# Gates of a gated delta rule layer as seven block products, and the first convolution step on ScalarE

### Which function is being tuned?

```python
def gated_deltanet(h, w_in, conv_w, a_log, dt_bias, o_norm_g, w_out):
    proj = h @ w_in
    qkv, gate, a_raw, b_raw = jnp.split(proj, [3072, 4096, 4104], axis=-1)
    qkv = jax.nn.silu(causal_dwconv(qkv, conv_w))        # 4 taps
    q, k, v = jnp.split(qkv, [1024, 2048], axis=-1)
    g = -jnp.exp(a_log) * jax.nn.softplus(a_raw + dt_bias)
    beta = jax.nn.sigmoid(b_raw)
    ...                                                  # chunked scan gives o
    o = rmsnorm_2(o, o_norm_g) * jax.nn.silu(gate)
    return o @ w_out
```

### What does the change do?

The gate's product of 512 tokens x 1024 features x 1024 columns is cut into two halves along each of the three, and made of seven block products in place of eight, with sums of weight blocks and of token blocks made beforehand by VectorE. Each product p takes two units of weights, and each unit 12 matmuls: 14 units in place of 8. The same table `SEVEN` already serves the kernel's last stage. The sums of token blocks are made while the q, k, v units run (`row_sum`), as are the first two sums of weights; ScalarE and VectorE split the sums into `hi` and `lo`. The products are put together in `m.gate` by copies (ScalarE) and additions (VectorE). The gate's units have three pairs of weight buffers. The first tap of the convolution becomes a scaled copy by ScalarE. The load of one slab of output weights is put after the gate, and the next stage uses other banks.

```diff
-    NQ = QKV + 8
+    NQ = QKV + DOWNS
+    PLACES = ((0, 0), (1, 0), (0, 1), None, (0, 0), (1, 1), (1, 0))
+    SUM_OF = (None, None, 3, 1, 7, 5, None)
...
+    def held_by(q):
+        return q - NB if q < QKV else None if q == QKV else q - 3
...
-        stream(sp, m, I, S_GOUT, S_GOUT + 2, lambda s: (w_lo, 4 * (s - S_GIN + 1) - AHEAD))
+        stream(sp, m, I, S_GOUT + 1, S_GOUT + 2, lambda s: (w_lo, 4 * (s - S_GIN + 1) - AHEAD))
+        stream(sp, m, I, S_GOUT, S_GOUT + 1, lambda s: (used, NQ))
...
         for q in range(QKV, NQ):
-            n, i = divmod(q - QKV, 4)
...
+            p, j = divmod(q - QKV, 2)
+            hi, lo = buffer_of(q)
+            rows = rows_of(p)
             pe.wait_ge(w_lo, q + 1 - AHEAD)
-            for t in range(TT):
...
+            if j == 0:
+                if p < 2:
+                    pe.wait_ge(conv, 3 * (QKV - 6 + 2 * p))
+                else:
+                    pe.wait_ge(*((gate_copied, 2), (gate_added, 2), (gate_copied, 4), (gate_copied, 6), (gate_added, 4))[p - 2])
+                if p in (2, 3, 4, 6):
+                    pe.wait_ge(row_lo, {3: 1, 2: 2, 4: 3, 6: 4}[p])
+            for t in range(2):
+                tok = slice(t * P, (t + 1) * P)
                 for k in range(2):
...
+                    for n, (x, y) in enumerate(((rows[0], hi), (rows[0], lo), (rows[1], hi))):
+                        mm = pe.matmul(bank[:, bank_of(p, t), :], x[:, 2 * j + k, tok], y[:, k, :], ...
+            mm.then_inc(used, 1)
...
     def vector(dve):
...
+        row_sums = ((f3, a11, a21, ALU.subtract), (f4, l11, l21, ALU.subtract), (f3, f3, f4, ALU.add),
+                    (f2, a22, f3, ALU.subtract), (f2, f2, l22, ALU.add),
+                    (f1, f2, a11, ALU.add), (f1, f1, l11, ALU.add),
+                    (f4, a12, f2, ALU.subtract), (f4, f4, l12, ALU.add))
...
         for u in range(QKV):
...
-            dve.wait_ge(used, u + 1)
-            if u >= 2:
-
-                dve.wait_ge(stored, u - 1)
...
-            dve.tensor_scalar(a, x, tap(CONV_W - 1), None, ALU.mult).then_inc(conv, 1)
+            dve.wait_ge(tapped, u + 1)
             for d in range(1, CONV_W):
-                dve.wait_ge(conv, 4 * u + d)
+                if d > 1:
+                    dve.wait_ge(conv, 3 * u + d - 1)
                 dve.scalar_tensor_tensor(out=a[:, d:], in0=x[:, :T - d], ...).then_inc(conv, 1)
                 if d == 1 and u + NB >= AHEAD + NB:
                     rest(u + NB)
-        for q in range(QKV + NB, NQ):
-            rest(q)
+            if 8 <= u < 8 + len(row_sums):
+                row_sum(u - 8)
+            if u in (18, 19):
+                weight_sum(u - 18)
+            if u == 20:
+                rest_rows(3, 1)
+        g = QKV
+        rest(g + 2)
+        weight_sum(2)
+        rest(g + 3)
+        weight_sum(3)
+        rest_rows(2, 2)
+        rest(g + 4)
+        rest(g + 5)
+        add(1)
+        rest_rows(4, 3)
+        rest(g + 6)
+        weight_sum(4)
+        weight_sum(5)
+        rest(g + 7)
+        weight_sum(6)
+        rest_rows(6, 4)
+        rest(g + 8)
+        weight_sum(7)
+        rest(g + 9)
+        rest(g + 10)
+        rest(g + 11)
+        add(4)
+        rest(g + 12)
+        rest(g + 13)
+        add(5)
 
     def scalar(act):
...
         for u in range(QKV):
             if u + NB >= AHEAD + NB:
                 leading(u + NB)
...
                 act.activation(tm[:, 3], tm[:, 2], ACT.Ln, bias=m.ones[:, 0:1]).then_inc(act_step, 1)
-            act.wait_ge(conv, 4 * u + 4)
+            if u == 20:
+                leading_rows(3, 1)
+            act.wait_ge(used, u + 1)
             if u >= 2:
                 act.wait_ge(stored, u - 1)
+            at = V_CONV + (CONV_W - 1) * QKV + u
+            act.activation(acc[:, u % 2, :], bank[:, u % 8, :], ACT.Copy, scale=m.vecs[:, at:at + 1]).then_inc(tapped, 1)
+            if u == QKV - 1:
+                leading_rows(2, 2)
+                leading(QKV + 2)
+            act.wait_ge(conv, 3 * u + 3)
             act.activation(sig[:, u % 2, :], acc[:, u % 2, :], ACT.Sigmoid).then_inc(sig_ready, 1)
...
+        g = QKV
+        leading(g + 3)
+        copy(0)
...
+        leading(g + 13)
+        copy(6)
...
 def gdn_pairs(nc, m, I):
...
-        return (2 if n < 2 else 6) + n % 2
+        return (2 if 2 <= n < 4 else 6) + n % 2
...
-        pe.wait_ge(rows.gate_out, TT + 2)
         turn(0)
         turn(1)
+        pe.wait_ge(rows.gate_added, 6)
+        turn(2)
+        turn(3)
+        pe.wait_ge(rows.gate_copied, 8)
```

More of the change, by code:

```diff
@@ L2484, in gdn_project @@
     partial = m.small("rate_parts", [P, T], 4 * KB)
-    NQ = QKV + 8
+    NQ = QKV + DOWNS
+    third = [m.scratch(f"gdn_w_{n}2", [P, KD * P], 40 + 4 * i, F32R) for i, n in enumerate(("hi", "lo"))]
+    s3 = [m.scratch(f"gate_rows_{n}", [P, 4, T // 2], 32 + 4 * i, F32R) for i, n in enumerate(("hi", "lo"))]
+    f3, f1, f2, f4 = [m.gate[:, 2 * a:2 * a + 2, c * COLS:(c + 1) * COLS].rearrange("p t (r n) -> p t r n", n=T // 2)
+                      for a in range(2) for c in range(2)]
+    PLACES = ((0, 0), (1, 0), (0, 1), None, (0, 0), (1, 1), (1, 0))
+    SUM_OF = (None, None, 3, 1, 7, 5, None)
     w_in = m.sem("w_rates_in")
@@ L2489, in gdn_project @@
     used = m.sem("gdn_w_used")
-    gate_ready = m.sem("gdn_gate_ready")
+    gate_copied, gate_added = m.sem("gate_sum_copied"), m.sem("gate_sum_added")
+    row_step, row_hi, row_lo = m.sem("gate_row_step"), m.sem("gate_row_hi"), m.sem("gate_row_lo")
+    weight_sums = m.sem("gate_weight_sums")
+    tapped = m.sem("gdn_conv_tapped")
     zeroed, fold_ready, parts_ready, parts_out, folded, rates_out = [
@@ L2496, in gdn_project, with quads, row_place, rows_of @@
     stored = m.sem("gdn_conv_stored")
-    gate_out = m.sem("gdn_gate_out")
     g_set, beta_set = m.sem("g_log_set"), m.sem("beta_set")
     m.gdn_rows = Shared()
-    m.gdn_rows.stored, m.gdn_rows.gate_out, m.gdn_rows.g_set, m.gdn_rows.beta_set, m.gdn_rows.act_step = stored, gate_out, g_set, beta_set, act_step
+    m.gdn_rows.stored, m.gdn_rows.gate_copied, m.gdn_rows.gate_added, m.gdn_rows.g_set, m.gdn_rows.beta_set, m.gdn_rows.act_step = stored, gate_copied, gate_added, g_set, beta_set, act_step
+    def quads(v):
+        return v.rearrange("p (a b) n -> p a b n", a=2)
+    def row_place(at):
+        f, half = at
+        return [x[:, 4 * f:4 * f + 4, half * (T // 2):(half + 1) * (T // 2)] for x in h]
+    def rows_of(p):
+        return [v[:, :, :] for v in s3] if PLACES[p] is None else row_place(PLACES[p])
+    def weight_block(half_of, j):
+        n, f = half_of
+        return m.ring[:, slot_of(S_GIN + 6 + n), 4 * f + 2 * j:4 * f + 2 * j + 2, :]
+    def weight_unit(q):
+        if q < QKV:
+            return slab_part(m, S_GIN + q // 4, q % 4, False)
+        return weight_block(SEVEN[(q - QKV) // 2][0], (q - QKV) % 2)
+    def buffer_of(q):
+        if q < QKV:
+            return [shaped(b, False) for b in bufs[q % NB]]
+        return [shaped(b, True) for b in (third, bufs[0], bufs[1])[(q - QKV) % 3]]
+    def held_by(q):
+        return q - NB if q < QKV else None if q == QKV else q - 3
+    def bank_of(p, t):
+        return 2 * SEVEN[p][2] + t
+    def gate_part(p, t):
+        half, n = SEVEN[p][4]
+        return m.gate[:, 2 * half + t, n * COLS:(n + 1) * COLS]
     def sync(sp):
@@ L2527, in tensor @@
         for q in range(AHEAD, QKV):
-            hi, lo = [shaped(b, False) for b in bufs[q % NB]]
+            hi, lo = buffer_of(q)
             pe.wait_ge(w_lo, q + 1 - AHEAD)
@@ L2532, in tensor @@
             if q >= 8:
-                pe.wait_ge(conv, 4 * (q - 7))
+                pe.wait_ge(conv, 3 * (q - 7))
             for k in range(KD):
@@ L2545, in tensor @@
         for q in range(QKV, NQ):
-            n, i = divmod(q - QKV, 4)
-            hi, lo = [shaped(b, True) for b in bufs[q % NB]]
+            p, j = divmod(q - QKV, 2)
+            hi, lo = buffer_of(q)
+            rows = rows_of(p)
             pe.wait_ge(w_lo, q + 1 - AHEAD)
-            for t in range(TT):
-                if i == 0:
-                    pe.wait_ge(conv, 4 * (QKV - 8 + 4 * n + t + 1))
-                for k in range(2):
[L2553 to L2556, removed]
@@ L2557, in tensor @@
-            if q < NQ - 1:
-                mm.then_inc(used, 1)
+            if j == 0:
[7 more added lines that the diff above has]
+                tok = slice(t * P, (t + 1) * P)
+                for k in range(2):
+                    for n, (x, y) in enumerate(((rows[0], hi), (rows[0], lo), (rows[1], hi))):
+                        mm = pe.matmul(bank[:, bank_of(p, t), :], x[:, 2 * j + k, tok], y[:, k, :],
+                                       start=(SEVEN[p][3] and j == 0 and k == 0 and n == 0), stop=(j == 1 and k == 1 and n == 2),
+                                       skip_group_check=True)
@@ L2560, in vector, with split_done @@
+            mm.then_inc(used, 1)
     def vector(dve):
```

(107 more changed lines are left out.)

### What does the profiler show before the change?

The page is one execution under the profiler, slowest core; times in us unless marked ns, Lnnn a source line. Parts: engine busy times, 40 slices in busy tenths (PEclk is TensorE's granted clock), DMA queues, the critical chain, the costliest instruction groups (busy, mean ns, idle before and its releaser), DMA issues. The chain is left out here.

```text
span 1671.6 us, 26238 instructions
## 1 busy us (share of the span) xinstructions
PE 1608.1 (96%) x11092; PEld 1141.1 (68%) x11092; DVE 866.4 (52%) x1273; ACT 645.7 (39%) x1102; POOL 85.4 (5%) x70
## 2 busy tenths in 40 slices
PE   6999999998999999999998999999999999999997
PEld 4787888767764444434433478887887898888886
DVE  4446454189762122222221377754648648576768
ACT  5325774322551111111101254324567345444445
POOL 0010000000010000000000012220230000000000
PEclk9999999999999999999999999999999999999999
DMA  9321011256279999999999952210002160414111
GB/s 369 111 99 53 1 51 51 101 202 217 103 279 420 429 430 430 429 429 430 429 431 428 418 198 101 101 53 1 2 4 89 57 233 26 176 46 157 51 51 51
DMA packets 68908, 323.38 MB, mean 193 GB/s; under 512 B 6620, under 2 KB 11052, under 8 KB 55096
## 3 DMA queue, kind: packets, MB, share of 16 engines
q1 hardware_dynamic: 67912, 319.51, 48.1%
q10 hardware_dynamic: 880, 2.20, 0.3%
HBM read 315.41 MB, written 6.29 MB: 192 GB/s over the span
## 5 line engine op out<-in xcount | busy, mean ns | idle before, releaser
L3842 DVE TENSOR_TENSOR mlp_w_lo<-ring,mlp_w_hi 128x1024 fp32r<-128x1024 f32 x84 | 102.7, 1226 | 93.0 <-ACT mlp_w_hi L3778 92.9
L2301 PE MATMUL bank<-ring,xinT 128*64 128x512 f32 x528 | 117.8, 594 | 3.6 <-DMA ring<-w_gate 3.6
L2301 PE MATMUL bank<-expert_slab,xinT 128*64 128x512 f32 x480 | 107.2, 594 | 2.8 <-DMA expert_slab<-w_gate 2.8
L272 PE MATMUL bank<-h4T_hi,mlp_w_hi 128*128 128x512 f32 (+1 forms) x288 | 105.4, 366 | 0.0
L272 PE MATMUL bank<-h4T_lo,mlp_w_hi 128*128 128x512 f32 (+1 forms) x288 | 105.2, 365 | 0.0
L272 PE MATMUL bank<-h4T_hi,mlp_w_lo 128*128 128x512 f32 (+1 forms) x288 | 105.2, 365 | 0.0
L3778 ACT ACTIVATE mlp_w_hi<-ring 128x1024 fp32r<-128x1024 f32 x84 | 88.9, 1058 | 38.4 <-PE bank L3733 38.4
L272 PE MATMUL bank<-hT_hi,in_w_hi 128*128 128x512 f32 (+1 forms) x256 | 96.7, 378 | 1.8 <-ACT v L649 1.8
L272 PE MATMUL bank<-hT_hi,in_w_lo 128*128 128x512 f32 (+1 forms) x256 | 89.8, 351 | 0.0
L272 PE MATMUL bank<-hT_lo,in_w_hi 128*128 128x512 f32 (+1 forms) x256 | 89.5, 349 | 0.0
L2301 PEld LDWEIGHTS bank<-ring,xinT 128*64 128x64 f32 x528 | 37.1, 137 | 76.5 <-issue 72.4
(11 more groups left out here) (532 smaller groups left out, 3649.8 us busy)
## 6 DMA issues: line engine op xcount, KB each, us to landing
expert_slab<-w_down SPq DMA_DIRECT2D x18, 2048.0 KB, 27.2
ring<-w_up SPq DMA_DIRECT2D x17, 2048.0 KB, 22.5
ring<-w_gate SPq DMA_DIRECT2D x16, 2048.0 KB, 21.1
expert_slab<-w_gate SPq DMA_DIRECT2D x15, 2048.0 KB, 22.6
expert_slab<-w_up SPq DMA_DIRECT2D x15, 2048.0 KB, 24.0
ring<-mlp_w SPq DMA_DIRECT2D x15, 2048.0 KB, 8.5
ring<-w_down SPq DMA_DIRECT2D x14, 2048.0 KB, 25.1
ring<-w_ada SPq DMA_DIRECT2D x8, 2048.0 KB, 7.6
```

Source lines behind the costliest of these rows:

```text
L272: mm = pe.matmul(out, x, y, start=(start and i == 0), stop=(stop and i == 2))
L2301: mm = pe.matmul(bank[half * H:(half + 1) * H, b, :], xin[:, 4 * r + k, (e % 2) * H:(e % 2 + 1) * H], expert_part(m, s, k, half), start=(r ...
L3842: dve.tensor_tensor(lo, weight_source(unit), hi, ALU.subtract).then_inc(w_lo, 1)
```

### How fast was the old version?

| | |
|---|---|
| time, median of 3 runs | 1676.69 us |
| time of the profiled execution | 1673.4 us |
| its span | 1671.6 us |
| TensorE busy (share of the span) | 1608.1 us (96%) |
| VectorE busy | 866.4 us (52%) |
| ScalarE busy | 645.7 us (39%) |
| GpSimd busy | 85.4 us (5%) |
| granted TensorE clock, mean | 0.995 |

### Did it help?

Change in run time: +0.48%.

The changed kernel takes 1684.17 us (median of 7 runs, 1680.01 to 1687.24), the kernel before 1676.69 us: 1.0048 times as long, 95% interval 1.0032 to 1.0063. The change costs 7.5 us.

The account below looks back on a forecast made before the run. It took TensorE to bound the stage, with ScalarE and VectorE left no slack to feed it; 5.4 us saved against waits and copies summed to +3.0 us: 1679.5 us, between 1673 and 1684.

Parts of the forecast that it names:

- Matmuls saved: Gate on TensorE: 168 matmuls left of 192, 24 x 0.227 us removed from the path, -5.4 us.
- The small steps for the rates: ScalarE at unit 7: held until 1026.99, the tap queues behind, `rest(9)` ends near 1029.5, TensorE wants it at 1027.9: +1.6 us.
- 0.07 us lost in each of the 14 later rounds: q, k, v units behind unit 7's delay: never caught up, 0.07 us more lost per round, +1.0 us.
- The split of a sum of token blocks on ScalarE at unit 20: q, k, v units: a row split on ScalarE at unit 20 adds 1.0 us.
- The wait for the gate's second unit of weights: Gate: `rest(25)` comes a 5.5 us round after `rest(24)`, while a unit lasts TensorE only 2.7 us: +2.8 us.
- The other waits in the gate: VectorE's sums, splits and additions, about 1.2 us each, between rests outlast the matmuls three times: +1.5 us together.
- The two copies at the end: Gate's end: two copies, not one, between the last matmul and the next stage's squares, +0.5 us.
- The strongest way to the other side: Round under 5.44 us, only the gate's short waits remain: about 3.5 us gained, 1673 us; faster by over 0.2%: 0.18.
- Its second half: The rival's consequence: unit 7's delay is caught up before the gate, only its short waits remain, about 3.5 us gained.
- the delay of unit 7: q, k, v units: the tap queues behind the rates' small steps on ScalarE, TensorE loses 1.6 us, never caught up.

### Why the prediction had the side right and the size wrong

The prediction said slower, by 3.0 us, 1679.5 us; it took 1684.17 us, slower by 7.5 us and 0.2 us beyond the range. The main cause of the outcome is the one it named, an order on ScalarE. For each q, k, v unit ScalarE copies the next weights to `hi` (`leading`; VectorE's `rest` makes `lo` from it), does the convolution's first tap, waits for VectorE's taps and takes the sigmoid. With `leading` in front of the tap, VectorE gets its work late, and this round takes 5.55 us where TensorE's unit takes 5.44 us, so nothing is ever caught up. With the tap put in front of `leading` and nothing else changed, the kernel took 1676.02 us, 1.0005 times the kernel before (0.9991 to 1.0018), instead of 1.0048 times.

The step that failed is the price of the waits in its sum, "-5.4 + 1.6 + 1.0 + 1.0 + 2.8 + 1.5 + 0.5 = +3.0 us": each wait of TensorE was priced by its length alone, and TensorE's clock was put at nothing without a reason. After the longest wait, 2.48 us idle, nine steps of TensorE took 1.6 us more than at the higher clock. Most other terms are there in the trace, several of them set too small:

- Matmuls saved, 5.4 us: right, 192 became 168.
- The small steps for the rates, which hold ScalarE at unit 7, 1.6 us: the step to unit 9's first matmul grew from 0.23 to 2.27 us, so 2.0 us. ScalarE came to these steps 0.25 us late, since its rounds were too long already in the units before (its `leading` of unit 7 starts at 1025.32 us; 1022.52 before, and the whole section starts 2.55 us later). The tap takes 0.67 us, not 0.60. A wait also costs some 0.1 us behind it: the next step is 0.34 us in place of 0.227.
- 0.07 us lost in each of the 14 later rounds, 1.0 us: 0.11 us in each, 1.5 us. The prediction's own figures (TensorE's unit of 5.44 us, less ScalarE's slack of 0.72, plus 0.9 for the tap) make the round 5.6 us and not its 5.5; it measured 5.55. Another 0.4 us went at unit 11, where one sum of token blocks and the rates' small steps fall together on VectorE. That was not in the sum.
- The split of a sum of token blocks on ScalarE at unit 20, 1.0 us: 0.9 us (a step of TensorE of 1.16 us, where the first long step of the other units is 0.30).
- The wait for the gate's second unit of weights, 2.8 us: 2.65 us, with 2.48 us idle.
- The other waits in the gate, 1.5 us: three, 1.7 us idle, which lengthen three steps of TensorE by 2.2 us together. The prediction counted VectorE's steps at 1.2 us; beside GpSimd three of them take 2.06 to 2.31 us.
- The two copies at the end, 0.5 us: right, the next stage's squares begin 1.17 us after the last matmul's step; before the change 0.70 us after it.
- Missing: the clock, the 1.6 us above. With matmuls that nobody reads put into that wait, the granted clock stayed at 1.00 in the one profile taken; but they ended later than the wait would have, and the kernel still took 1683.92 us. So the price is read from the steps and not shown by a faster kernel.

With these figures the sum is 6.4 us in place of 3.0, and the 0.1 us behind each of seven waits makes it some 7.1 us. By the profiles 7.6 us were lost: 7.1 us from the projection's stage to the gate's last matmul, called the section here, and 0.5 us at its end.

A lower clock in the next stage is seen besides, the figure behind the five engines' busy times:

```profile
1181.00:1191.00 10.00, 10.00 (x73) 9.10 (x72) 4.51 (x10) 6.28 (x11) 1.68 (x2) 0.83 0.00 0
```

Before the change the clock is 1.00 throughout that stage, and the stage took 1.6 us less. The fall is in the profiles of the kernel with the tap first and of the one with matmuls in the gate's wait too, and not in those of the kernels that have only the seven products or only the tap on ScalarE. What sets it off there was not tried, and how much of it is in the medians, which differ by 7.5 us, is not shown. Another 1 us of the spans' difference lies behind that stage and is unexplained.

Most of the loss comes with the tap by itself. With the tap on ScalarE and the gate left in eight units the kernel took 1680.31 us, 5.7 us over the kernel before on that chip; with the seven products and the tap left on VectorE 1674.20 us, 0.5 us under it; together they cost 7.5 us. In the gate the two do meet: with units of 5.4 us, a round of 5.5 us between two runs of `rest` left no wait there; with units of 2.7 us it is a wait of 2.5 us, and the low clock behind it.

The strongest way to the other side, that the round stays under 5.44 us and about 3.5 us are gained, fell at the first half. Its second half was tried by putting the tap first: the round is then TensorE's, the delay of unit 7 vanishes, and the gain is still nothing that can be measured. The saved 5.4 us go to waits for VectorE in the gate, four with the tap on VectorE and five with the tap first, 3.1 and 3.3 us idle, to the longer steps behind them, and to the copies at the end. Part of those waits is GpSimd's doing: with two of its products moved to the end of the gate, and the tap on VectorE, TensorE's waits fell to 1.4 us and the section took 166.3 us, 2.3 us less than before the change. The whole kernel's time, 1674.81 us, was 0.9992 times that of the kernel before (0.9983 to 1.0001), so a gain is not shown.

### What carries over to other kernels?

Where engines hand work round in a fixed order, add up the whole loop, from one engine's step to the same step of the next unit, and compare it with the bottleneck's time for a unit; a step moved to an engine that is 39% busy can still lengthen the loop, and then its place in that engine's order is what counts. What feeds the other engines soonest goes first. When a scheme makes units shorter, everything that was hidden behind a long unit has to be counted again: the wait is then the difference between the loop and the shorter unit (2.5 us here), and a pause of TensorE can be followed by a lower clock on top (1.6 us here).

### What did the runs show of the hardware?

- VectorE's additions and subtractions of two SBUF operands (1024 elements) take 1.22 us alone and 2.06 to 2.33 us beside GpSimd's products of 512 elements; GpSimd's pair of products took 3.82 us beside them and 2.86 us later in the gate, where VectorE has more pauses. The Trainium skill, SBUF — State Buffer, section "SBUF: two separate sides", says that a VectorE instruction with two SBUF inputs and a GpSimd instruction that reads SBUF share a pair of ports, which the one that starts first holds for its whole length while the other is blocked. The trace agrees in so far as both engines' steps are longer side by side; which of them held the ports is not in it.
- TensorE's granted clock fell behind some pauses and not behind others of the same length: of two pauses of 1.87 us in front of the same unit, in two kernels, one was followed by steps of 0.43 us and the other was not, nor was one of 1.89 us; one of 2.48 us was, and where that one was filled with matmuls the clock stayed at 1.00 (one profile each).
- A scaled copy from PSUM on ScalarE (512 columns, one factor for each partition) takes 0.67 to 0.69 us; the plain copy of the same size takes 0.60 us.
